# A decoder layer on 8 cores: projection order, scores, compression and weight tile places rearranged

## The chip, the cores and the metric

The kernel runs on the 8 cores of one Trainium2 chip, all of them at once and without exchange: each core makes 64 of the 512 tokens. The metric is the device time in microseconds of the slowest core; a lower time is better. TensorE is called PE here, its weight loads PEld, VectorE DVE, ScalarE ACT, GpSimd POOL, and the engine that issues most transfers SP.

## The reference

One decoder layer (`DEPTH = 1`) of width 1024 over 512 tokens, in float32:

```python
h = rmsnorm(x, attn_norm[i])
q, kc, vc, ks, vs, kw, vw, gate_logit = jnp.split(h @ w_in, splits, axis=-1)
...
k_cmp = compress(kc, ...); v_cmp = compress(vc, ...)   # gelu(blk @ w1) @ w2 on blocks of 32 tokens
...
o = gc[..., 0:1] * o_cmp + gc[..., 1:2] * o_sel + gc[..., 2:3] * o_win
...
x = x + y                                              # y = o @ w_out
x = x + conv_glu_mlp(rmsnorm(x, mlp_norm[i]), ...)     # up, causal width-3 conv, silu(g) * a, down
return rmsnorm(x, final_norm)
```

There are 16 query heads in 4 groups, and three branches (compressed, selected, window), each a softmax with a distance term. With 512 tokens the selected and the window branch see every earlier token, so both are plain causal attention with keys and values of their own.

## The kernel before

Each core sees a window of 512 tokens that ends with its own 64. Keys and values are made for the whole window (`T = 512`), queries and all that follows for the 64 own tokens, and also for the two tokens ahead of them (the halo, which the convolution needs). All weights come as 102 tiles of 128 x 1024 float32 (512 KB), which SP issues in one fixed order (L391); SP is a strict queue, and ahead of the issue of a tile stands a wait until the tile that lay in its place before is used. `slot_of` gives the place: 10 ring places, and 14 more (`LATE`) from tile 30 on, which lie where the projection's parts had been.

The order of every engine is written out by hand, with semaphores between the engines. PE's order is the skeleton:

1. **Projections of the window.** Weights and normed input are split in a high part (`wh`, `hT_h`, made by ACT) and a low part (`wl`, `hT_l`, made by DVE), and each product is made three times at full PE rate: `project`, L904 to L906, 24 products of 512 columns for a tile. Four tiles, one for each group, give keys and values for compression; for the first, PE waits ahead of each of the 8 input blocks until its low part is there. After three tiles stand thin sums for the norm (L935 to L939), after the fourth the row of norms (L944), then queries in full float32 (`own_tokens` L914, `halo_tokens` L921) and gates (L953, L954). Then follow four more tiles (keys of two branches) and four of V (L1060).
2. **Compression.** The first layer `w1` (L1087) takes 64 products with the weights stationary and 128 columns of blocks moving. Every third step carries a pair of score products (`scores`, L989) into the two banks `tr[0]` and `tr[1]`; DVE masks them (L738), ACT makes the exponentials (L527), POOL scales them (L462). Each pair waits until DVE has masked the last one.
3. **Probabilities.** After the compressed scores (L1045) PE turns the 16 wide score tiles and the small halo tile with 68 transposes (L1014), whose results DVE and ACT copy out in turn. Then come the products with V (L1106) and with the compressed values (L1109).
4. **W_out and the MLP.** `own_tokens` and `halo_tokens` with the 8 tiles of W_out, then six chunks of the up projection (`CHUNKS`): 16 products for the own tokens (L1162) and 32 for the halo (L1177) in a whole chunk, the last chunk being half as large. The transposes of a chunk stand in the middle of the next (`channels`), POOL begins its convolution (L473) and DVE ends it (L861). Then the down projection over 22 tiles (L1188), the last norm and the store.

PE counts as used a tile of the up projection when its halo products are done. In the page and the trace a float32 product is recorded as two PE instructions, one of the split products or a transpose as one.

## Time and profile before

| | us |
|---|---|
| median of 2 runs (lowest, highest) | 255.75 (255.38, 256.12) |
| the profiled execution | 255.9 |
| its span on core 1, the slowest; all cores | 254.1; 250.2 to 254.1 |
| PE busy | 239.7 (94%) |
| DVE, ACT, POOL busy | 97.8, 67.4, 56.8 |
| moved by DMA | 57.95 MB, mean 228 GB/s |

The span runs from the first to the last instruction of the slowest core; the profiled execution's own time is 1.8 us more. Busy PE includes pipelined time, and a PE at half its clock is just as busy. Times without another name are microseconds from the span's start on core 1.

### The profile page before, as it was taken

What the parts mean: (1) busy time and instruction counts of PE and PEld (TensorE: products, weight loads), DVE (VectorE), ACT (ScalarE), POOL (GpSimd) and SP (SyncE); (2) the same over time, 40 slices, a digit from 0 to 9 for tenths busy, and PEclk for the clock granted to TensorE, in tenths of its full rate; (3) what the DMA queues carried; (4) which work ended last, traced back from release to release, by engine and by line L of the source; (5) the groups of instructions that cost most, each with busy time, mean ns of one, the idle gap of its engine ahead of it and who ended that gap; (6) DMA issues with size and microseconds to landing.
All of it is one profiled execution on the core that took longest, in us unless ns stands there. A gap on an engine that the chain in (4) does not pass through costs nothing.

```text
span 254.1 us, 4076 instructions; the slowest of 8 cores (250.2 to 254.1 us)
## 1 busy us (share of the span) xinstructions
PE 239.7 (94%) x1658; PEld 147.5 (58%) x1658; DVE 97.8 (39%) x248; ACT 67.4 (27%) x131; POOL 56.8 (22%) x111
## 2 busy tenths in 40 slices
PE   8699999999999999997959999999999999999990
PEld 8478873578888887755749653434344443463330
DVE  3473626513453100556486500200345261547002
ACT  4469003084211103565313400101020203022001
POOL 3001070004960000225590000010505050452000
PEclk9859999979999999999997999999999999999996
DMA  6999980499934200999996000399999999999931
GB/s 181 262 307 292 320 303 14 110 281 295 351 111 157 86 0 0 295 285 315 324 321 281 0 3 0 129 266 374 310 333 337 333 333 337 300 303 338 346 147 41
DMA packets 16578, 57.95 MB, mean 228 GB/s; under 512 B 1840, under 2 KB 2480, under 8 KB 16560
## 3 DMA queue, kind: packets, MB, share of 16 engines
q1 hardware_dynamic: 15840, 56.50, 68.7%
q10 hardware_dynamic: 720, 1.20, 1.8%
q8 instruction: 13, 0.21, 0.4%
q14 instruction: 5, 0.04, 0.1%
HBM read 57.43 MB, written 0.26 MB: 227 GB/s over the span
## 4 chain that ended last, share of the span: by engine, by line
PE 61%; issue 20%; POOL 7%; DVE 4%; DMA 4%; ACT 1%; SPq 0%; POOLq 0%; DVEq 0%
PE bank L1060 9%; POOL conv L473 7%; PE bank L904 6%; PE bank L905 6%; PE bank L906 6%; PE bank L914 6%; PE bank L1087 5%; PE bank L1162 4%; DMA xT_s<-xT 4%; PE bank L989 3%; PE bank L1106 3%; PE bank L1014 3%; PE bank L921 3%; PE bank L1177 1%; PE bank L953 1%
## 5 line engine op out<-in xcount | busy, mean ns | idle before, releaser
L1162 PE MATMUL bank<-slot,hT 128*64 128x512 f32 (+1 forms) x192 | 40.7, 563 | 0.0
L904 PE MATMUL bank<-hT_h,wh 128*128 128x512 f32 x64 | 27.2, 425 | 2.7 <-DVE hT_l L679 2.7
L473 POOL TENSOR_SCALAR conv<-uT,vec 128x64 f32<-128x64 f32 x44 | 18.6, 438 | 43.1 <-ACT uT L522 43.1
L905 PE MATMUL bank<-hT_h,wl 128*128 128x512 f32 x64 | 26.6, 415 | 0.0
L906 PE MATMUL bank<-hT_l,wh 128*128 128x512 f32 x64 | 26.4, 413 | 0.0
L515 ACT ACTIVATE wh<-slot 128x1024 fp32r<-128x1024 f32 x12 | 12.7, 1056 | 45.8 <-DMA slot<-weights 26.9
L861 DVE SCALAR_TENSOR_TENSOR conv<-uT,vec,conv 128x64 f32<-128x64 f32 x88 | 21.1, 281 | 9.6 <-POOL conv L473 4.4
L1162 PEld LDWEIGHTS bank<-slot,hT 128*64 128x64 f32 x192 | 12.6, 136 | 20.9 <-issue 20.0
L666 DVE TENSOR_TENSOR wl<-slot,wh 128x1024 fp32r<-128x1024 f32 x12 | 15.6, 1302 | 23.0 <-ACT wh L515 23.0
L738 DVE CUSTOM_DVE_ANT_0 prob<-bank,bias 128x512 f32<-128x512 f32 (+1 forms) x17 | 11.1, 688 | 26.6 <-PE bank L989 24.0
L1177 PE MATMUL bank<-slot,hT2h 128*32 128x256 f32 (+1 forms) x384 | 20.3, 363 | 0.0
L1188 PE MATMUL bank<-slot,aT 128*64 128x512 f32 x88 | 19.3, 594 | 0.0
L1087 PEld LDWEIGHTS bank<-blk,slot 128*128 128x128 f32 x128 | 15.2, 191 | 7.0 <-issue 6.9
L456 POOL TENSOR_TENSOR blk<-c,vec 128x256 f32<-128x256 f32 x16 | 13.4, 872 | 23.9 <-PE bank L963 23.9
L1177 PEld LDWEIGHTS bank<-slot,hT2h 128*32 128x32 f32 x384 | 11.6, 110 | 10.4 <-issue 4.4
L429 POOL TENSOR_TENSOR rstd_tok<-meansq,half_pow 128x6 f32<-128x6 f32 (+2 forms) x3 | 2.6, 872 | 66.7 <-DVE meansq L840 37.4
L1087 PE MATMUL bank<-blk,slot 128*128 128x128 f32 x128 | 17.0, 282 | 0.0
L904 PEld LDWEIGHTS bank<-hT_h,wh 128*128 128x128 f32 x64 | 12.9, 202 | 6.5 <-issue 2.2
L440 POOL TENSOR_SCALAR bias<-tab 128x512 f32<-128x512 f32 (+1 forms) x9 | 6.5, 737 | 40.8 <-DVE mn L738 40.8
L527 ACT ACTIVATE prob<-prob,mn 128x512 f32<-128x512 f32 (+1 forms) x17 | 12.1, 714 | 13.1 <-DVE mn L738 13.1
L906 PEld LDWEIGHTS bank<-hT_l,wh 128*128 128x128 f32 x64 | 13.0, 203 | 2.9
L628 ACT ACTIVATE u_tok<-bank,u_factor 128x512 f32<-128x512 f32 (+1 forms) x6 | 3.9, 652 | 40.5 <-PE bank L1177 40.5
(172 smaller groups left out, 313.3 us busy)
## 6 DMA issues: line engine op xcount, KB each, us to landing
slot<-weights SPq DMA_DIRECT2D x102, 512.0 KB, 13.1
xT_s<-xT SPq DMA_DIRECT2D x4, 512.0 KB, 10.2
tab<-positions ACTq DMA_DIRECT2D x1, 673.5 KB, 12.3
x<-x_own SPq DMA_DIRECT2D x1, 256.0 KB, 8.6
fgain<-final_gain SPq DMA_DIRECT2D x1, 256.0 KB, 14.3
out<-result SPq DMA_DIRECT2D x1, 256.0 KB, 2.0
wg<-w_gate ACTq DMA_DIRECT2D x1, 192.0 KB, 9.7
w2k<-w_k ACTq DMA_DIRECT2D x1, 128.0 KB, 13.2
```

Source lines behind the costliest of these rows:

```text
L473: g_.tensor_scalar(conv[:, c % 2, side, b, :], uT[:, c % 2, side, b, HALO:Q], vec[:, V_TAP + 2 * 2 * FT + m:V_TAP + 2 * 2 * FT + m + 1], v ...
L666: v_.tensor_tensor(wl[:, r, :], slots[slot_of(SPLIT[i])[0]][:, :], wh[:, r, :].bitcast(F32), ALU.subtract).then_inc(dve_low, 1)
L861: v_.scalar_tensor_tensor(conv[:, c % 2, side, b, :], uT[:, c % 2, side, b, tap:tap + OWN], gain(V_TAP + tap * 2 * FT + m), conv[:, c % 2, ...
L904: t_.matmul(dst[:, :], wh[:, s, c], hT_h[:, k, :], start=(k == 0), stop=False)
L905: t_.matmul(dst[:, :], wl[:, s, c], hT_h[:, k, :], start=False, stop=False)
L906: m = t_.matmul(dst[:, :], wh[:, s, c], hT_l[:, k, :], start=False, stop=(k == KT - 1))
L914: m = t_.matmul(dst[OWN * z:OWN * z + OWN, :], h[:, HALO:Q], slots[slot_of(n)[0]][:, DH * z:DH * z + DH], start=first, stop=last)
L1060: m = t_.matmul(bank[t][:, :], h_[:, k, ts], w_[:, s, 512 * kk:512 * kk + 512], start=(k == 0 and h_ is hT_h and w_ is wh), stop=(k == KT ...
L1087: m = t_.matmul(bank[2 * c + h][:, 0:P], w, blk[:, c, m_, :, :].rearrange("p g n -> p (g n)"), start=(m_ == 0), stop=(m_ == CJ - 1))
L1162: t_.matmul(bank[c % 2][OWN * z:OWN * z + OWN, 0:w], hT2[:, k, :], side(k, z), start=(k == 0), stop=(k == KT - 1))
L1177: m = t_.matmul(bank[2 + c % 2][HTOK * q:HTOK * q + HTOK, 0:w // 2], hT2h[:, k, :], slots[slot_of(n)[0]][:, col + w // 2 * q:col + w // 2 ...
L1188: m = t_.matmul(sc[0][OWN * h:OWN * h + OWN, :], aT[:, f, :], slots[slot_of(N_DOWN + f)[0]][:, 512 * h:512 * h + 512], start=(f == 0), sto ...
```

## The change

It has these parts, in the order of the program:

- **Start.** The input is loaded in 8 blocks of 256 KB instead of 4 of 512 KB, and its first block is issued ahead of the weights. The weight tiles of the first projection are cut by input blocks (two blocks for all four groups in each) instead of by groups, and the first comes in two halves. `project_blocks` makes, for each input block, four products high by high, four with the low weights, then four with the low input, and waits for the low parts only ahead of those. `WARM` falls from 24 to 18.
- **Queries and gates.** The queries of the own tokens now stand ahead of the thin sums, the row of norms behind the halo queries. Gates take 8 products instead of 16. ACT issues its larger transfer (`tab`) after its squares and another weight split.
- **Scores.** Two pairs of scores stand in each of the four V tiles, over four banks instead of two, and the halo scores behind V.
- **Compression.** The blocks are stationary and 256 columns of `w1` move: 32 products instead of 64. The result is turned with two transposes a side (`turn_gel`). All 17 score tiles are transposed between the products of `w1` (`T_ORDER`, `W1_PLACES`). The compressed probabilities take 3 transposes instead of 9, and the first half of the products with V comes ahead of them.
- **Places.** `LATE` grows from 14 to 23: more buffers that are dead by then are used for tiles, in an order of their own (`tile_places`), and the waits of SP are written for each kind.
- **Halo of chunk 3.** The 32 halo products of the fourth chunk are taken from PE. DVE makes them with 16 instructions of 128x1024 (`halo_tiles`: 6 ahead of the convolution of chunk 0, 6 ahead of chunk 1, 4 ahead of chunk 2), and 8 products by a 0/1 matrix (`sum_halo`) add them over the partitions.
- **End.** The last three down tiles are summed in two banks by halves, so that adds, squares and the product with the gain start by halves.

The core of the diff:

```diff
+            x_block(0)
+            sp.dma_start(slots[0][:, 0:DH], w_d[0, :, 0:DH]).then_inc(first_in, 16)
+            sp.dma_start(slots[0][:, DH:D], w_d[0, :, DH:D]).then_inc(slot_in[0], 16)
+            x_block(1)
...
+                    if N_HALO <= before < N_HALO + KT:
+                        sp.wait_ge(halo_mult, HALO * (before - N_HALO + 1))
                 elif s == RING:
-                    wait_used(sp, N_V + 3)
+                    sp.wait_ge(blk_done, 4 * GROUPS)
+                elif s == RING + LATE_C2:
+                    wait_used(sp, N_V + 3)
+                elif s == RING + LATE_C2 + LATE_PARTS:
+                    sp.wait_ge(masked, PROBS)
+                elif s == RING + LATE_C2 + LATE_PARTS + LATE_KEYS:
+                    sp.wait_ge(tr_ready, SPAIRS)
...
+            def project_blocks(i):
+                s = (N_KCVC + i) % SPLIT_RING
+                for kk in range(2):
+                    k = 2 * i + kk
+                    def products(w_, h_):
+                        for g in range(GROUPS):
+                            c = slice((GROUPS * kk + g) * P, (GROUPS * kk + g + 1) * P)
+                            m = t_.matmul(bank[g][:, :], w_[:, s, c], h_[:, k, :], ...)
+                        return m
+                    pe.wait_ge(hT_h_done, k + 1)
+                    products(wh, hT_h)
...
+                    products(wl, hT_h)
+                    pe.wait_ge(hT_done, k + 1)
+                    m = products(wh, hT_l)
...
+                    if t == 1:
+                        scores(2 * i)
+                        scores(2 * i + 1)
+            halo_scores()
...
-                    for h in range(HH):
-                        w = slots[slot_of(n)[0]][:, m_ % 4 * HID + h * P:m_ % 4 * HID + h * P + P]
-                        m = t_.matmul(bank[2 * c + h][:, 0:P], w, blk[:, c, m_, :, :].rearrange("p g n -> p (g n)"), start=(m_ == 0), stop=(m_ == CJ - 1))
+                    w = slots[slot_of(n)[0]][:, m_ % 4 * HID:m_ % 4 * HID + HID]
+                    m = t_.matmul(bank[2 * c][:, 0:HID], blk[:, c, m_, :, :].rearrange("p g n -> p (g n)"), w, start=(m_ == 0), stop=(m_ == CJ - 1))
...
+            def halo_tiles(first, end):
+                for k in range(first, end):
+                    tile = slots[slot_of(N_HALO + k)[0]]
+                    wait_tile(dve, N_HALO + k)
+                    for t in range(HALO):
+                        if k == 0:
+                            v_.tensor_scalar(acc[:, t, :], tile[:, :], hT2h[:, k, t:t + 1], 1.0, ALU.mult, ALU.mult).then_inc(halo_mult, 1)
+                        else:
+                            dve.wait_ge(halo_mult, HALO * (k - 1) + t + 1)
+                            v_.scalar_tensor_tensor(acc[:, t, :], tile[:, :], hT2h[:, k, t:t + 1], acc[:, t, :], ALU.mult, ALU.add).then_inc(halo_mult, 1)
...
-                for k in range(KT):
+                for k in range(KT if c != DVE_CHUNK else 0):
```

**The order on PE at its start.** Before: the warm-up, then for each input block one product of each kind for one group.

```order
L927 MATMUL bank<-ones 128x128 x24
L904 MATMUL bank<-hT_h,wh 128x512
L905 MATMUL bank<-hT_h,wl 128x512
L906 MATMUL bank<-hT_l,wh 128x512
L904 MATMUL bank<-hT_h,wh 128x512
```

Now, at the same place:

```order
L1092 MATMUL bank<-ones 128x128 x18
L1056 MATMUL bank<-hT_h,wh 128x512 x4
L1056 MATMUL bank<-hT_h,wl 128x512 x4
L1056 MATMUL bank<-hT_l,wh 128x512 x4
L1056 MATMUL bank<-hT_h,wh 128x512 x4
```

An input block now feeds 12 products in a row, where it fed 3.

**The order on PE behind V.** Before: `w1` with the scores in it (`kT_72` and `kT_73` are the keys of the two branches, `blk` the blocks).

```order
L1060 MATMUL bank<-wl,hT_h 128x512
L1087 MATMUL bank<-blk,slot_117 128x128 x6
L989 MATMUL bank<-kT_72,qT 128x512 x2
L1087 MATMUL bank<-blk,slot_117 128x128 x2
L1087 MATMUL bank<-blk,slot_118 128x128 x4
L989 MATMUL bank<-kT_73,qT 128x512 x2
L1087 MATMUL bank<-blk,slot_118 128x128 x4
```

Now, from the last product of V on:

```order
L1242 MATMUL bank<-wl,hT_h 128x512
L1158 MATMUL bank<-kT_73,q_halo 32x512
L1158 MATMUL bank<-kT_74,q_halo 32x512
L1158 MATMUL bank<-kT_73,q_halo 32x512
L1158 MATMUL bank<-kT_74,q_halo 32x512
L1262 MATMUL bank<-slot_121,blk 128x256 x2
L1175 MATMUL bank<-ident,prob 128x128 x4
L1262 MATMUL bank<-slot_121,blk 128x256 x2
L1175 MATMUL bank<-ident,prob 128x128 x4
```

The scores have gone forward into V, and the transposes, which stood behind `w1`, have taken their place.

**The order on DVE at the first chunks of the up projection.** Before: the mean of squares, then the convolution of chunk 0 and its silu.

```order
L840 TENSOR_SCALAR meansq<-bank 128x2
L850 COPY uT<-bank 128x4x2 x2
L861 SCALAR_TENSOR_TENSOR conv<-uT,vec,conv 128x64 x16
L867 SCALAR_TENSOR_TENSOR th<-th,conv 128x256
L869 SCALAR_TENSOR_TENSOR aT<-th,conv 128x256
```

Now (`acc` holds the halo sums of chunk 3, `slot_` the weight tiles):

```order
L957 TENSOR_SCALAR meansq<-bank 128x2
L996 TENSOR_SCALAR acc<-slot_153,hT2h 128x1024 x2
L999 SCALAR_TENSOR_TENSOR acc<-slot_129,hT2h,acc 128x1024 x2
L999 SCALAR_TENSOR_TENSOR acc<-slot_130,hT2h,acc 128x1024 x2
L967 COPY uT<-bank 128x4x2 x2
L978 SCALAR_TENSOR_TENSOR conv<-uT,vec,conv 128x64 x16
L984 SCALAR_TENSOR_TENSOR th<-th,conv 128x256
L986 SCALAR_TENSOR_TENSOR aT<-th,conv 128x256
L999 SCALAR_TENSOR_TENSOR acc<-slot_131,hT2h,acc 128x1024 x2
```

Six wide instructions stand ahead of each of the first two convolutions.

## Rows read from the trace of the kernel before

**Rows 1.** The page: GB/s in 40 slices of 6.35 us.

```profile
GB/s 181 262 307 292 320 303 14 110 281 295 351 111 157 86 0 0 295 285 315 324 321 281 0 3 0 129 266 374 310 333 337 333 333 337 300 303 338 346 147 41
```

**Rows 2.** Windows, core 1: from:to, us, busy of each engine, PEclk, DMA share, GB/s.

```profile
10.25:37.43 27.18, 26.54 (x117) 21.35 (x118) 13.75 (x15) 11.16 (x17) 5.55 (x6) 0.87 0.98 304
37.43:52.64 15.21, 15.21 (x131) 6.99 (x130) 7.90 (x11) 3.61 (x5) 0.00 (x0) 0.98 0.33 85
52.64:77.25 24.61, 24.61 (x107) 20.32 (x108) 9.83 (x11) 9.98 (x17) 13.42 (x16) 0.94 0.81 268
77.25:99.01 21.76, 21.76 (x98) 18.02 (x98) 3.14 (x3) 4.18 (x5) 0.00 (x0) 1.00 0.16 53
99.01:127.30 28.29, 26.91 (x174) 18.09 (x173) 14.60 (x49) 14.07 (x36) 9.56 (x15) 1.00 0.90 276
127.30:152.49 25.19, 21.58 (x188) 16.41 (x189) 12.78 (x31) 6.89 (x15) 5.81 (x8) 0.93 0.41 149
163.82:248.00 84.18, 84.18 (x704) 34.48 (x703) 28.27 (x115) 11.72 (x26) 19.61 (x47) 1.00 0.95 313
```

**Rows 3.** Timeline of the start and the end: start us, us, engine, instruction, idle before.

```profile
5.19 1.06 ACT L515 ACTIVATE wh<-slot 128x1024 fp32r<-128x1024 f32 x1 [2.53 <-DMA slot<-weights]
10.25 0.47 PE L904 MATMUL bank<-hT_h,wh 128*128 128x512 f32 x1 [2.09 <-DVE hT_l L679]
...
246.55 0.14 PEld L1188 LDWEIGHTS bank<-slot,aT 128*64 128x64 f32 x2 [0.29 <-DMA slot<-weights]
...
248.77 0.63 ACT L653 ACTIVATE sq<-x 128x512 f32<-128x512 f32 x1 [14.11 <-DVE x L878]
```

**Rows 4.** The chain that ended last, in order of time: start us, us, what.

```profile
17.26 0.43 PE bank L904
...
18.55 0.23 PE bank L905
...
30.59 0.79 PE bank L935 x8
37.43 0.86 PE bank L944 x2
...
45.30 3.59 PE bank L921 x64
...
51.58 0.24 PE bank L953 x2
...
100.35 1.06 PE bank L989 x4
101.41 1.53 PE bank L1087 x12
...
133.54 3.29 PE bank L1014 x16
...
138.13 4.03 PE bank L1014 x36
...
192.32 3.34 POOL conv L473 x8
...
203.89 3.34 POOL conv L473 x8
```

**Rows 5.** Spans and granted clock of two of the cores.

```profile
core 1: 254.1 us, clock 0.965
core 2: 250.2 us, clock 0.998
```

**Rows 6.** Groups of instructions by line: count, busy us, mean ns, idle before.

```profile
L679 DVE SCALAR_TENSOR_TENSOR hT_l<-xT_s,vec,hT_h 128x512 fp32r<-128x512 f32 x8 | 5.6, 748 | 3.5 <-ACT hT_h L540 3.5
L540 ACT ACTIVATE hT_h<-xT_s,vec 128x512 fp32r<-128x512 f32 x8 | 5.3, 714 | 4.3 <-DMA xT_s<-xT 4.3
```

**Rows 7.** Line 666, the low weights: duration in ns, lowest, median, highest.

```profile
L666 DVE TENSOR_TENSOR wl<-slot,wh x12: 1219/1226/1669, 6.3 to 83.9; 128x1024 fp32r<-128x1024 f32 x12
```

**Rows 8.** Transfers: KB each, median us from issue to landing.

```profile
vec<-vectors ACTq DMA_DIRECT2D x1, 112.0 KB, 4.6
```

More of the change, by code:

```diff
@@ new lines, in weighted_compressed @@
+            def weighted_compressed(h):
+                for g in (2 * h, 2 * h + 1):
+                    r = slice(NC * g, NC * g + NC)
+                    m = t_.matmul(bank[h][half(g), 0:GQ], vc[r, :], pc_T[r, :], start=False, stop=True)
+                m.then_inc(o_ready, 1)
+            pe.wait_ge(pt_act, HALO_PLACE // 2 + 2)
+            pe.wait_ge(pt_dve, HALO_PLACE // 2)
+            pe.wait_ge(c_step, 3)
+            pe.wait_ge(v_done, TB)
+            for b in range(BRANCHES):
+                weighted(0, b)
@@ L1173, in _ @@
                     pe.wait_ge(hT2_done, 2)
-                for k in range(KT):
+                for k in range(KT if c != DVE_CHUNK else 0):
                     for q in range(4):
```

502 lines of the change are left out of this document (314 added, 188 removed).

## The prediction, made before the changed kernel was run

> **What bounds the kernel now.** I read the windows by stage first. PE is busy nearly without a break: 26.5 of 27.2 us in the first projection, all of the queries and of the keys, all of V, 26.9 of 28.3 us in the first layer of compression, and all of the 84.18 us of up and down projection [rows 2]. Only behind the compressed scores is it idle for long: 25.19 less 21.58 is 3.6 us. So the time is the sum of PE's work, of its start (first product at 10.25) and end, of about 5 us of waits, and of stretches in which its granted clock stood at the lower level, 1.2 GHz. Those show in the chain: a split product takes 0.43 us at 17.26 and 0.23 at 18.55 [rows 4], and 16 transposes take 3.29 us at 133.54, while 36 take 4.03 at 138.13. The reader is to see in the windows that the clock was low only in three of them (0.87, 0.94, 0.93): behind the wait at the start, behind the thin gate products, and behind the idle time ahead of the transposes. Core 2, whose clock was 0.998, ends 3.9 us ahead of core 1 with 0.965 [rows 5], so this is worth about that much.
>
> The second bound stands close behind. In the 84.18 us the DMA engines have a share of 0.95 at 313 GB/s [rows 2], and one of the last weight loads waits for its tile, at 246.55 [rows 3]. A faster PE would run into the weights there. Yet DMA stands still in slices 15, 16, 22, 24 and 25 and nearly so in 23 [rows 1], since no place is free.
>
> **Start (term A).** Before, 96 products begin at 10.25 and end with the window at 37.43; 1.2 us of it are the thin sums (0.79 in the chain for four of the ten, with the pause behind them), which now stand later. Now PE needs for its first four products one input block in its high part and half a tile. The gain vector is issued at 0.72 and takes 4.6 us to land [rows 8], so 5.3; the first 512 KB of weights had been split from 5.19 on [rows 3], and now 512 KB hold both the block and the half tile. ACT then takes 0.71 [rows 6] and half of 1.06 with some start-up, 0.6: PE begins at 6.6. From there each input block brings 12 products, 2.7 us at 0.227 (21.76 by 96, [rows 2]), and costs ACT 0.71 + 0.53, DVE 0.75 + 0.61 (half of [rows 7]), and DMA 512 KB, which is 1.7 us at the 304 GB/s of this window; so PE stays behind all three and has no cause to wait again. 6.6 + 21.8 + 0.4 for the first low part is 28.8, where it was 36.2: 7.4 less, if the clock stays up. What took it down on core 1 was the 2.09 us of idle time ahead of 10.25 and a second pause. The new first pause is 0.3 us (18 warm-up products end near 6.3). With all of the old penalty, 16 products at 0.43 instead of 0.23, 3.2 us, it is 4.2. I take **-6.2**, a little over a third of the penalty.
>
> **Queries, sums, gates (terms B and C).** 15.21 us before. Queries, halo and row stay as they are; the gates went from 0.234 each for 16 (3.74) to 8 of the same kind: -1.9, and KS waits about 0.2 more for ACT's copy of the row, which now comes late: **-1.7** (bounds -1.0 and -2.2). The squares, sums and roots have 7 us of own queries and 3.59 us of halo products [rows 4] as cover; DVE's sum ends near 29 and PE asks for it near 36. Behind the gates the products ran at 0.43 for 3 us on core 1, 1.5 us lost. With half as many thin products I take half: **-0.8** (0 to -1.8).
>
> **V to W_out (term D).** 75.2 us before (77.25 to 152.49). Scores only move: 8 pairs of 1.06 [rows 4]. A pair now comes every 3.8 us on average, over four banks, while before one came every 2.6 (100.35 with 101.41 behind it) over two; so DVE's masks keep up, and the 1.4 us of waits in the window from 99.01 go. First layer: 64 products at 1.53 by 6 = 0.255 are 16.3; 32 with 256 columns cost 0.43 each by the row of norms (0.86 for 512 columns, [rows 4]), 13.8, or 0.51, the price of two old ones, 16.3: -2.5, bound 0. The 68 transposes stay; the 16 slow ones cost 1.5 more than at 0.112 (4.03 by 36): -1.5, if PE has not been idle ahead of them, and now it has not. Between products of another kind each may cost 0.02 more: +1.2. Compressed transposes from 9 to 3, four new ones of the gelu: -0.1. Of the old 3.6 us of idle time a piece remains: the value side of the gelu waits behind the compressed softmax in DVE's queue. Before, softmax and gelu ran together from the compressed scores (done 1.3 us into the window at 127.30) to the first transpose at 133.54, 4.9 us. One behind the other, with a copy between, I count some 8 us (an estimate: the 4.9 and the gelu's and the copies' 3), and as cover 2.9 us of `w1` and transposes and 3.8 us of products with V, which is half of the work with V in the window. So a stall of 1.3, and 0.3 for the output copies: -3.6 + 1.6 = -2.0. Sum: -1.4 - 2.5 - 1.5 + 1.2 - 0.1 - 2.0 = **-6.3** (bounds -2.3 and -8.5).
>
> **Halo of chunk 3 (term E).** PE loses 32 products, 3.59 us as in the halo rows [rows 4], and gets 8 of the same width, 0.9: -2.7. DVE gets 16 instructions of 1024 elements; the nearest row is the low weights, 1.23 us in the median, 1.67 at most [rows 7], and the 512-column form of the same operation took 0.75 [rows 6]; I take 1.25. Let U be the start of the up projection; a chunk has a pitch of 11.57 (192.32 to 203.89, [rows 4]), and DVE has 5.1 us of other work in it (28.27 by 5.5). The first six lie in idle time (U+6.5 to U+14; the convolution starts at U+16.2). The next six start behind the silu at U+24.1 and end at U+31.6, convolution and silu to U+37.9, the last four to U+42.9; PE wants the sum at U+44.6. So 1.7 us of slack, and POOL's convolution (3.34 us for 8, [rows 4]) runs at the same time. The low weights took 1.67 instead of 1.22 where POOL was busy with blocks. I put half of the full cost of that (below) in: -2.7 + 1.4 = **-1.3** (bounds -2.7 and +1.5).
>
> The Trainium skill has a rule against this part (SBUF — State Buffer, Who interferes with whom): a VectorE instruction with two inputs in SBUF and a GpSimd instruction that reads SBUF shut each other out for a whole instruction. The trace's 1.67 against 1.22 agrees with it. By that rule POOL and DVE would queue over 3.3 us in each of two batches, which costs 2.6 + 1.8 us, less the slack 2.8 us; by the median row alone nothing.
>
> **End (term F).** 248.0 to 254.1. The add and the square go over half the columns (0.69 to 0.43, and 0.63, [rows 3], to about 0.45), and the product with the gain is made ahead: **-0.7** (-0.3 to -1.3).
>
> **Places.** At no cost or gain of their own, but the cover of all the rest: PE's last stretch shrinks to some 81.5 us, while its 26.3 MB at 313 GB/s need 84. With 9 more tiles ahead (4.7 MB, 15 us) DMA ends about 12 us before PE. They do get there: between the end of V (near 100) and the halo part of W_out (near 146) lie 46 us, the 27 tiles that may then be issued need 45 us at 313 GB/s, and the waits of SP fall due in their order (V, masks, transposes, `w1`).
>
> **Sum.** -6.2 - 1.7 - 0.8 - 6.3 - 1.3 - 0.7 = -17.0. Against the profiled execution, 254.1 - 17.0 = 237.1 for the span, and with the 1.8 us around it 238.9; that execution's own 255.9 is 0.15 above the median, so 238.7.
>
> **The rivals.**
> - *DVE late with the halo tiles.* With the full queueing on POOL the sum comes 2.8 us late, and the silu and convolution behind it push the next chunk too: E is +1.5, 241.5. For it speaks 1.67 us in rows 7, against it that the first batch lies in idle time.
> - *The waits move instead of going.* PE's order is fixed, and between V and W_out it now waits on copies, scaled rows and the gelu at 20 places. If the 5 us of idle time before stay in other places: 243.7. Against it: POOL begins to scale when eight tiles have their sums, in the third V tile, some 10 us ahead of the first transpose.
> - *The change doesn't do what it says for the supply.* If the new places are not filled, the last stretch needs 84 us again: 241.2.
> - *Clock.* If the thin transposes and the waits in `w1` bring 1.2 GHz for two stretches of 3 us each, and the start keeps its penalty: +2 and +3, 243.7.
> - *Slower than before.* One mechanism: DVE becomes the bound in the up projection. With x us for each of the 16 instructions, the sum is ready at U + 23 + 16x; PE waits from x = 1.35 on, with every convolution in line, and the 17 us are eaten up at about x = 2.5, where the time would be 256; slower by 2% from x = 2.7. The nearest row has 1.23, its highest 1.67: this is unlikely.
>
> **How the numbers follow.** Chances: the forecast 0.55; DVE late 0.14; waits moved 0.14; supply 0.05; clock 0.07; slower by DVE 0.02; faster than all of this, with every term at its favourable end (-22.9, 232.9), 0.03. The predicted time is **238.7 us**. The forecast's own range, with terms halfway to their bounds, is 235 to 241.5. The range for 8 in 10 reaches over the rivals up to 246 (all waits moved and the clock as well, in part), and down to **233**, where all terms reach their ends. About 2% is what a measurement of this kernel can tell from no change: 250.6 or less is 0.94, within 2% 0.04, slower 0.02.
>
> **What would show it.** First product at 6.6 and end of the first projection near 29 (A); the first product of V near 68 to 70 instead of 77 (B, C); W_out near 139 instead of 152.5 (D), with PE idle for less than 3 us in between and PEclk 1.00; a chunk 3 of 8.9 us where the others have 11.6, with no wait ahead of `sum_halo` above 1.5 us (E); no weight load that waits for DMA from U on. A PE clock of 0.5 in the first 20 us, over 4 us of idle time between V and W_out, or halo instructions of 1.7 us would make the forecast wrong.

## The result and the profile after

| | kernel before | changed kernel |
|---|---|---|
| timed median of this comparison | 255.65 us (10) | 259.51 us (11) |
| lowest and highest | 254.54 to 276.78 | 258.76 to 269.15 |
| profiled execution | 255.9 us | 237.33 us |
| same two kernels on another chip (e5) | 254.91 us | 234.73 us |

The ratio of this comparison is 1.015, with a 95% interval of 1.011 to 1.019, so the two kernels differ by less than 2% in it. The prediction was 238.7 us in a range of 233 to 246, so it was wrong. The profiled execution of the same kernel took 237.33 us, and the other chip gave a ratio of 0.921 (0.9196 to 0.9224). In 27 of the 41 executions of the changed kernel on the first six chips one or more pairs of neighbouring cores (0 and 1, 2 and 3, ...) had a mean granted clock near 0.88 and a span near 257 us (up to 267 in one execution), while the other cores of the same execution took 232 to 236 us. Of 53 executions of the kernel before on the same chips 52 took 253.8 to 256.4 us; one took 276.78, and the clocks of its cores are not on record. (Nor is the first comparison's chip; it is counted as one of its own.) Two questions follow: what the change is worth on a core without this, and what brings it on.

First a core without it. The windows by stage of the changed kernel, core 2, with the columns of [rows 2]; the stages are start, projection and own queries; keys; V with all scores; `w1` with the transposes; the products with V; up and down projection (sums to gates, W_out and the end lie between and behind these rows):

```profile
7.40:38.50 31.10, 28.99 (x127) 19.60 (x125) 15.01 (x14) 12.06 (x18) 1.90 (x1) 1.00 0.92 267
45.50:71.10 25.60, 25.12 (x124) 21.02 (x123) 16.57 (x20) 12.26 (x19) 16.19 (x20) 1.00 0.92 298
71.10:101.60 30.50, 30.50 (x130) 20.08 (x131) 13.60 (x37) 14.38 (x33) 8.77 (x13) 1.00 0.33 112
101.60:127.20 25.60, 25.60 (x169) 20.82 (x168) 12.37 (x34) 8.23 (x18) 6.04 (x9) 1.00 0.90 273
127.20:137.30 10.10, 9.98 (x96) 5.57 (x97) 4.80 (x17) 1.74 (x5) 0.00 (x0) 1.00 1.01 341
148.00:229.00 81.00, 81.00 (x671) 33.40 (x665) 46.62 (x132) 11.94 (x26) 29.45 (x47) 1.00 0.82 271
```

PE is busy nearly without a break in each of them but the first, and its granted clock is 1.00 in all. In the last of them DMA has a share of 0.82 where it had 0.95 [rows 2]. The page's transfer rates show that the weights end ahead of PE, in slice 37 of 40, and that the standstills of [rows 1] in the middle are shorter:

```profile
GB/s 158 241 238 228 298 295 201 184 291 342 327 263 156 0 245 203 0 83 279 305 310 346 340 330 355 315 310 330 340 332 319 361 333 297 325 310 207 0 0 45
```

The start, from the timeline (start us, us, engine, instruction, idle before), answers to [rows 3]:

```profile
4.67 0.72 ACT L618 ACTIVATE hT_h<-xT_s,vec 128x512 fp32r<-128x512 f32 x1 [2.02 <-DMA vec<-vectors]
5.93 0.63 ACT L621 ACTIVATE wh<-slot 128x512 fp32r<-128x512 f32 x1 [0.54 <-DMA slot<-weights]
7.41 1.17 PE L1056 MATMUL bank<-hT_h,wh 128*128 128x512 f32 x4
```

The chain that ended last, in order of time (start us, us, what), answers to [rows 4]. It shows the queries waiting for a weight tile, `w1` with its transposes, the gelu's turn and the way to W_out and U:

```profile
22.41 16.10 DMA slot<-weights
...
71.10 2.72 PE bank L1242 x12
...
104.53 0.44 PE bank L1175 x4
104.96 0.87 PE bank L1262 x4
...
130.93 0.38 PE bank L1188 x2
131.34 0.43 DVE gel L878
131.82 0.43 PE bank L1202 x16
...
137.29 7.02 PE bank L1079 x32
...
148.62 3.58 PE bank L1361 x16
...
177.13 7.19 POOL conv L553 x8
```

Two of PE's waits (what waited for what: us in total, times, longest):

```profile
PE bank L1079 <- DMA slot<-weights: 1.7, 2, 1.5
PE bank L1041 <- DVE c L805: 0.5, 1, 0.5
```

Now a core with it. No trace of the first comparison has one; the same kernel's trace in e6_control has. First the spans and clocks of its cores 0 to 2, then windows of core 0 (columns as above):

```profile
core 0: 256.9 us, clock 0.879
core 1: 257.0 us, clock 0.880
core 2: 233.1 us, clock 0.999
```

```profile
36.10:42.00 5.90, 5.90 (x90) 3.76 (x88) 2.42 (x3) 0.00 (x0) 4.13 (x3) 1.00 0.83 259
42.40:43.00 0.60, 0.60 (x7) 0.60 (x6) 0.17 (x1) 0.60 (x2) 0.60 (x2) 0.83 1.13 362
44.30:71.00 26.70, 26.70 (x106) 22.34 (x107) 14.70 (x18) 9.97 (x17) 13.44 (x16) 0.81 0.73 241
120.00:170.00 50.00, 49.93 (x322) 27.56 (x321) 16.09 (x46) 7.00 (x19) 0.00 (x0) 0.81 0.85 272
202.20:203.00 0.80, 0.80 (x22) 0.48 (x16) 0.57 (x2) 0.00 (x0) 0.80 (x3) 1.00 0.88 200
```

So the granted clock is 1.00 up to 42.4 us, 0.81 without a break up to about 202, and 1.00 again behind it, while core 2 keeps 1.00. PE is busy nearly throughout, so no wait causes the 24 us between the two cores. Two products of the keys, from the timeline of core 0, are 0.26 us apart:

```profile
44.68 0.43 PE L1042 MATMUL bank<-hT_h,wl 128*128 128x512 f32 x1
44.94 0.43 PE L1043 MATMUL bank<-hT_l,wh 128*128 128x512 f32 x1
```

Outside of the stretch twelve of them take 2.72 us (V, in the chain above), 0.227 each, so these split products take 15% more. Full float32 products lose more: the 16 of W_out for the own tokens (32 recorded instructions) take 22% longer on core 0 than on core 2. From the timelines of core 0 and of core 2:

```profile
149.31 8.63 PE L1079 MATMUL bank<-slot,oT 128*64 128x512 f32 x32
```

```profile
134.74 7.09 PE L1079 MATMUL bank<-slot,oT 128*64 128x512 f32 x32
```

In all, core 0 spends the 159.6 us of the stretch on work for which core 2 takes about 135 (an estimate: the spans differ by 23.8 us, and core 0 was 1.0 us ahead when the stretch began).

### The profile page after: what moved, and what is told of

Same layout as the page of the kernel before. It is cut to its first block, busy times and chain, and to the rows that moved or that the text cites. A ratio compares the mean times of both kernels' runs of the same rounds, so it can differ in the third digit from the quotient of the medians.

```text
span 235.5 us, 3885 instructions; the slowest of 8 cores (231.7 to 235.5 us)
## 1 busy us (share of the span) xinstructions
PE 227.2 (96%) x1530; PEld 136.4 (58%) x1530; DVE 118.4 (50%) x274; ACT 67.3 (29%) x133; POOL 66.8 (28%) x114
## 4 chain that ended last, share of the span: by engine, by line
PE 52%; issue 16%; DMA 13%; POOL 11%; SPq 2%; DVE 2%; ACT 1%; POOLq 0%; DVEq 0%; ACTq 0%
POOL conv L553 11%; PE bank L1242 10%; DMA slot<-weights 7%; DMA xT_s<-xT 7%; PE bank L1262 6%; PE bank L1361 5%; PE bank L1079 3%; PE bank L1150 3%; PE bank L1041 3%; PE bank L1272 3%; PE bank L1175 3%; PE bank L1043 3%; PE bank L1042 3%; PE bank L1086 3%; SPq L464 2%
## 5 line engine op out<-in xcount | busy, mean ns | idle before, releaser
L553 POOL TENSOR_SCALAR conv<-uT,vec 128x64 f32<-128x64 f32 x44 | 25.8, 604 | 30.7 <-ACT uT L602 30.7
L595 ACT ACTIVATE wh<-slot 128x1024 fp32r<-128x1024 f32 x11 | 11.6, 1058 | 35.4 <-DMA slot<-weights 18.7
L1262 PE MATMUL bank<-slot,blk 128*128 128x256 f32 x64 | 17.3, 385 | 0.0
L999 DVE SCALAR_TENSOR_TENSOR acc<-slot,hT2h,acc 128x1024 f32<-128x1024 f32 x14 | 17.0, 1276 | 0.0
L1392 PE MATMUL bank<-slot,aT 128*64 128x512 f32 x76 | 16.7, 595 | 0.0
L1380 PE MATMUL bank<-slot,hT2h 128*32 128x256 f32 (+1 forms) x320 | 16.6, 359 | 0.0
L1041 PE MATMUL bank<-hT_h,wh 128*128 128x512 f32 x32 | 12.7, 396 | 0.5 <-DVE c L805 0.5
L1242 PE MATMUL bank<-wh,hT_h 128*128 128x512 f32 x32 | 12.9, 404 | 0.0
L542 POOL TENSOR_SCALAR prob<-prob,rs 128x512 f32<-128x512 f32 (+1 forms) x17 | 11.4, 694 | 5.3 <-DVE rs L852 5.3
L1242 PE MATMUL bank<-wh,hT_l 128*128 128x512 f32 x32 | 12.5, 390 | 0.0
L1043 PE MATMUL bank<-hT_l,wh 128*128 128x512 f32 x32 | 12.5, 390 | 0.0
```

Source lines behind the costliest of these rows:

```text
L553: g_.tensor_scalar(conv[:, c % 2, side, b, :], uT[:, c % 2, side, b, HALO:Q], vec[:, V_TAP + 2 * 2 * FT + m:V_TAP + 2 * 2 * FT + m + 1], v ...
L999: v_.scalar_tensor_tensor(acc[:, t, :], tile[:, :], hT2h[:, k, t:t + 1], acc[:, t, :], ALU.mult, ALU.add).then_inc(halo_mult, 1)
L1041: t_.matmul(dst[:, :], wh[:, s, c], hT_h[:, k, :], start=(k == 0), stop=False)
L1043: m = t_.matmul(dst[:, :], wh[:, s, c], hT_l[:, k, :], start=False, stop=(k == KT - 1))
L1242: m = t_.matmul(bank[t][:, :], h_[:, k, ts], w_[:, s, 512 * kk:512 * kk + 512], start=(k == 0 and h_ is hT_h and w_ is wh), stop=(k == KT ...
L1262: m = t_.matmul(bank[2 * c][:, 0:HID], blk[:, c, m_, :, :].rearrange("p g n -> p (g n)"), w, start=(m_ == 0), stop=(m_ == CJ - 1))
```

## The experiments

What the runs had to settle changed as they came. e0 to e1 price the halo part and look for the first run's long cores; e2 to e4 add a pause or undo a part; from e5 on all is about the stretch at 0.81. The number of executions with at least one pair of cores in such a stretch is given as "3 of 4". A control of the same chip stands beside each, since chips differ.

**The changed kernel again, on another chip.**

> The changed kernel unchanged, to see where the time between its undisturbed span (about 235.5 us) and its median (259.5 us) lies. Theory A (PE's own density): on the long cores the granted clock is at 1.2 GHz for one closed stretch, about 60 us by (1 - 0.88) x 257 us / 0.5, at the same place of the program in each, and the rest of the span is as in the undisturbed execution; median 259 us. Theory B (scattered falls behind waits, as in the kernel before): many short stretches at the lower level, each behind an idle time of PE. Theory C (not the clock: transfers slower, memory shared by two cores): the clock is only a symptom and PE shows waits for weight tiles.

235.53 us median (234.56 to 259.32), against 254.93; 0.921 (0.919 to 0.924). 2 of 5 executions had such pairs. The theory of long times at half clock that this expectation holds falls with the windows above: the level is 0.81, and the stretch is one.

**The halo of chunk 3 back on PE** (same chip).

```diff
-DVE_TILES = {0: (0, 3), 1: (3, 6), 2: (6, 8)}
+DVE_TILES = {}
...
-                for k in range(KT if c != DVE_CHUNK else 0):
+                for k in range(KT):
```

The waits and the `sum_halo` products that belong to the part go with it.

> One part undone: the 32 halo products of chunk 3 are on PE again, VectorE's 16 wide instructions and the 8 summing products are gone. By PE's work alone 2.7 us more than the changed kernel in an undisturbed execution (about 240 us). Theory H (VectorE's wide instructions beside PE at full rate bring the lower clock): the median falls to about 240 to 243 us. Theory A (PE's density alone): the long cores stay, median 259 to 262 us.

Ratio 0.933 (0.930 to 0.937) where the changed kernel has 0.921, and 237.38 and 238.54 us where it has 234.56 to 235.53: the part is worth about 3 us. 1 of 4 executions had a stretch; the fourth took 241.49, with one core of 239.7 us whose clock was at the lower level from 14 to 17 us. POOL's convolution, by line (duration in ns: lowest, median, highest), first of the changed kernel, then of this one:

```profile
L553 POOL TENSOR_SCALAR conv<-uT,vec x44: 393/442/3299, 165.6 to 215.0; 128x64 f32<-128x64 f32 x44
```

```profile
L550 POOL TENSOR_SCALAR conv<-uT,vec x44: 387/440/648, 162.5 to 214.5; 128x64 f32<-128x64 f32 x44
```

With the halo tiles on DVE one convolution takes 3.3 us where none takes over 0.65 without them, and two batches of eight take 7.19 and 6.5 us in the timeline of POOL instead of 3.35. But PE has no wait for it.

**Control on a third chip, and three edits there.**

> The changed kernel again, as the control of the three beside it: 235.5 us where no core holds a lower granted clock, 259 us where one pair of cores does.

258.93 us median (234.96 to 259.44) against 255.36: a stretch in 5 of 6 executions; the one without took 234.96.

A wait of PE ahead of `w1`, for all probabilities that POOL scales:

```diff
             halo_scores()
+            pe.wait_ge(p_scaled, 11)
```

> One added wait: between V with its scores and the first layer of compression PE waits until 11 score tiles are scaled, some 4.5 us of idle time. By work alone 3 to 4.5 us more than the control (239 us). Theory A (a long stretch of PE without a pause lets a pair of cores fall to a lower granted clock): far fewer executions with long cores than the control, median 239 us. Theory S (the event is decided at the start of the program): as many as in the control, 4 us above it.

Stretch in 3 of 4; the other execution took 242.38 us, 7.4 more than the control's and not the 3 to 4.5 expected: PE stood still for 3.2 us, and its clock was then at the lower level for 3 us more (core 2). The first product held back until four input blocks are split:

```diff
-WARM = 18
+WARM = 24
...
+            pe.wait_ge(hT_done, 4)
             for i in range(GROUPS):
                 project_blocks(i)
```

> Start only: 24 warm-up products as before, and PE waits for the low part of the fourth input block, so that its first product comes near 11 us with an idle time of 2 to 3 us ahead, as in the kernel before. By work alone 0 to 3.6 us more than the control (if the queries wait for their tiles anyway, next to nothing). Theory A: long cores as in the control. Theory S: they go.

Stretch in 6 of 6, 267.9 us. Its cores without one took 240 to 243 us, 8 us more than the control's and not the 0 to 3.6 expected: the first product came near 14 us, behind 5.8 us of idle time, and the granted clock was at the lower level from 11.6 to 18.3 us (core 4), which gives this window a mean of 0.66:

```profile
15.00:20.00 5.00, 5.00 (x16) 3.96 (x16) 2.64 (x3) 2.29 (x4) 0.00 (x0) 0.66 0.84 265
```

The scores taken out of V and put behind it, with DVE's masks in one row:

```diff
-            masks(0, 2)
             lows(i_v + 3)
-            masks(2, 10)
+            masks(0, 10)
...
-                    if t == 1:
-                        scores(2 * i)
-                        scores(2 * i + 1)
+            for i in range(SPAIRS):
+                scores(i)
             halo_scores()
```

> Scores taken out of V and put in a row behind it. PE's work stays the same; masks come every 0.69 + 0.08 us and bound the row, so 8 pairs take 11 to 12 us instead of 8.5, and the first scaled tiles come later: 3 to 8 us more than the control (239 to 243 us). Theory P (PE in split products together with masks and exponentials on the other engines is what takes the clock down): fewer long cores. Theories A and S: as many as in the control.

Stretch in 4 of 5; without it 237.48 us, 2.5 more than the control (expected: 3 to 8). Two of these traces hold the stretch, and it begins ahead of every part that e1, e2 and e4 touch. Windows of core 0, of e2 and then of e3:

```profile
42.60:43.00 0.40, 0.40 (x4) 0.23 (x3) 0.00 (x0) 0.03 (x1) 0.40 (x1) 0.99 1.00 205
43.00:43.40 0.40, 0.40 (x5) 0.40 (x5) 0.00 (x0) 0.40 (x1) 0.40 (x2) 0.81 0.84 246
```

```profile
50.80:51.20 0.40, 0.40 (x4) 0.27 (x3) 0.00 (x0) 0.07 (x1) 0.40 (x2) 0.95 1.40 297
51.20:51.60 0.40, 0.40 (x5) 0.40 (x5) 0.00 (x0) 0.40 (x1) 0.40 (x1) 0.81 1.57 174
```

Both times the row of norms, which starts at 41.8 and near 49.8 us, had just been made, and the gates ran. This pointed at the order around the queries.

**The order around the queries, on a fourth chip.**

> The changed kernel again, as a control on this chip. What is looked for from here on: in the kernels so far some pairs of cores ran for about 160 us at a granted clock of 0.81 (seen in the traces of e2 and e3, from 0.7 to 1.3 us behind the start of the product that makes the row of norms, L1110), and the execution then took about 24 us longer. Expected: 234 to 236 us where no pair has such a stretch, 258 to 260 us where one has, in one half or more of the executions.

234.73 us (234.59 to 235.01), no stretch in 4. The thin sums behind the second query tile and the row ahead of the halo queries:

```diff
             for k in range(KT):
                 own_tokens(N_Q + k, tr[0], hq[:, k, P - Q:P], k == 0, k == KT - 1)
+                if k == 1:
+                    pe.wait_ge(const_ready, 3)
+                    pe.wait_ge(sq_added, 3)
...
+            pe.wait_ge(diag_done, 1)
+            t_.matmul(sc[1][:, :], ones[:, :], diag, start=True, stop=True).then_inc(row_ready, 1)
-            pe.wait_ge(const_ready, 3)
-            pe.wait_ge(sq_added, 3)
...
             for k in range(KT):
                 halo_tokens(N_Q + k, tr[1], hq[:, k, P - Q:P], k == 0, k == KT - 1)
-            pe.wait_ge(diag_done, 1)
-            t_.matmul(sc[1][:, :], ones[:, :], diag, start=True, stop=True).then_inc(row_ready, 1)
```

> Undoes the order around the queries: the thin sums stand behind the queries' second tile and the row of norms ahead of the halo's queries, where it follows 64-column products and not 32-column ones. Theory A, the stretch is triggered by the row's full-width product straight behind the halo's narrow queries: no stretch in any execution, 234 to 237 us in all. Theory B, it is triggered by how much TensorE has done since the start (the new start gives it no pause before 45 us), whatever the order: stretches as often as in the control, 258 to 260 us, beginning at the same time of about 42 to 43 us.

Stretch in 3 of 6; without it 234.4 to 235.9 us. So it does not keep the stretch away. Only the row, behind the gates:

```diff
             pe.wait_ge(diag_done, 1)
-            t_.matmul(sc[1][:, :], ones[:, :], diag, start=True, stop=True).then_inc(row_ready, 1)
             pe.wait_ge(wg_in, 16)
...
             m.then_inc(gate_ready, 1)
+            t_.matmul(sc[1][:, :], ones[:, :], diag, start=True, stop=True).then_inc(row_ready, 1)
```

> Moves only the row of norms from behind the halo's queries to behind the gates. Theory A: the row no longer follows the halo's queries but 48-column products of gates; stretches either vanish or begin some 2 us later with the row. Theory B: stretches as often as in the control. Undisturbed executions are up to 2 us longer than the control, since the row of norms is made 2 us later and the first keys wait for it.

Stretch in 1 of 4; without it 238.1 to 238.8, 3.5 us more (expected: up to 2): PE waits 2.2 us for DVE ahead of the keys, and its clock is then at the lower level from 46.2 to 49.6 us (core 0). The kernel before, with the changed kernel's order there:

```diff
             for g in range(GROUPS):
                 project(N_KCVC + g, bank[g])
-                if g == GROUPS - 2:
...
-                if g == GROUPS - 1:
...
             for k in range(KT):
                 own_tokens(N_Q + k, tr[0], hq[:, k, :], k == 0, k == KT - 1)
+            pe.wait_ge(const_ready, 3)
+            pe.wait_ge(sq_added, 3)
...
             for k in range(KT):
                 halo_tokens(N_Q + k, tr[1], hq[:, k, :], k == 0, k == KT - 1)
+            pe.wait_ge(diag_done, 1)
+            t_.matmul(sc[1][:, :], ones[:, :], diag, start=True, stop=True).then_inc(row_ready, 1)
```

> The kernel before with the changed kernel's order around the queries and nothing else of the change: own queries, thin sums, halo queries, row of norms, gates. Theory A: this part alone brings stretches at a clock of 0.81 to the kernel before as well, executions of 275 to 280 us in one half of them. Theory B: its start still has pauses on TensorE, so no stretches, and the time is that of the kernel before, 254 to 258 us.

257.69 us, ratio 1.011 (1.009 to 1.012), and 278.42 in 1 of 4. The row behind the halo's queries as the trigger (theory A) falls with e5_row_first. The single stretch in e5_before_queries settles nothing.

**How dense the start is, on a fifth chip.**

> The changed kernel as a control on this chip. 234 to 236 us where no pair of cores has the 160-us stretch at a granted clock of 0.81, 258 to 260 us where one has; how often depends on the chip as much as on the kernel so far (11 of 12 executions on one chip, 2 of 5, 5 of 6 and 0 of 4 on others).

258.87 us, stretch in 7 of 8. Thin products between the projection tiles:

```diff
                 project_blocks(i)
+                for _ in range(8):
+                    t_.matmul(tr[1][:, 0:1], ones[:, :], ones[:, 0:1], start=True, stop=True)
```

> The changed kernel with eight products of one column (about 1 us, nearly no load) behind each of the four projection tiles. Theory B (about 35 us of wide products without a break bring the stretch on): fewer stretches than in the control or none, at a price of 2 to 4 us, 237 to 239 us undisturbed. Theory C (the stretch comes by chance, at a rate that is the chip's and the program's whole load, not the first 40 us'): as many executions of 260 to 263 us as the control has of 258 to 260.

266.61 us, stretch in all 6, on up to all four pairs; cores without it took 239 to 241, 7 more than the control's and not the 2 to 4 expected, as each of the four breaks took 1.8 us. The breaks don't keep it away, which is against theory B. Their trace is the most telling one. Its timeline, then its windows, core 2:

```profile
33.99 1.84 PE L1096 MATMUL bank<-ones 128*128 128x1 f32 x16
35.76 7.46 PE L1079 MATMUL bank<-slot,hq 128*64 128x512 f32 x32
43.14 1.23 PE L1103 MATMUL bank<-ones,sq 128*128 128x1 f32 x8
```

```profile
40.80:41.00 0.20, 0.20 (x4) 0.04 (x2) 0.00 (x0) 0.00 (x0) 0.00 (x0) 1.00 0.00 0
41.00:41.20 0.20, 0.20 (x4) 0.10 (x2) 0.00 (x0) 0.00 (x0) 0.00 (x0) 0.89 0.00 0
41.20:41.60 0.40, 0.40 (x4) 0.14 (x2) 0.00 (x0) 0.00 (x0) 0.00 (x0) 0.81 0.00 0
```

The clock falls in the middle of the own queries, with DVE, ACT, POOL and DMA all at rest. So no instruction behind the own queries, no other engine and no transfer at that moment sets it off. The kernel before with a dense start:

```diff
-WARM = 24
+WARM = 72
...
+            pe.wait_ge(hT_done, KT)
+            pe.wait_ge(wh_done, 1)
             for g in range(GROUPS):
                 project(N_KCVC + g, bank[g])
```

> The kernel before with its start made dense: TensorE waits until the whole input is split (about 16.6 us; 72 warm-up products of 128 columns fill the time in place of 24) and then runs the projection without a pause. Theory B: stretches at 0.81 appear in the kernel before, executions of 278 to 290 us, as often as in the control. Theory C: it stays free of them as the kernel before is, 256 to 262 us.

261.81 us (261.7 to 261.95), no stretch in 4, on a chip where the changed kernel had it in 7 of 8. This is against theory B too: PE is busy without a pause from 3.7 to 58 us here (core 2), and the clock stays at 1.00.

**Order of the products or order of the queries, on a sixth chip.**

> The changed kernel as a control on this chip: 234 to 236 us without, 258 to 260 us with a 160-us stretch at a granted clock of 0.81 on a pair of cores.

237.66 us (235.17 to 259.42), stretch in 2 of 6. The projection's products of one bank in turn (high, low, high). The first product then needs the low part as well, and 30 warm-up products fill the time:

```diff
-WARM = 18
+WARM = 30
...
-                    products(wh, hT_h)
...
-                    products(wl, hT_h)
...
-                    m = products(wh, hT_l)
+                    for g in range(GROUPS):
+                        c = slice((GROUPS * kk + g) * P, (GROUPS * kk + g + 1) * P)
+                        t_.matmul(bank[g][:, :], wh[:, s, c], hT_h[:, k, :], start=(k == 0), stop=False)
+                        t_.matmul(bank[g][:, :], wl[:, s, c], hT_h[:, k, :], start=False, stop=False)
+                        m = t_.matmul(bank[g][:, :], wh[:, s, c], hT_l[:, k, :], start=False, stop=(k == KT - 1))
```

> The changed kernel with the projection's products in the order of the kernel before as far as its tiles allow: for each row block and group the high, the low and the high product one after the other in one bank, not four high products over four banks, then four low ones. The start is about 2 us later (the first product needs the low part too; 30 warm-up products instead of 18 fill the time). Theory D, the block order of the first 22 us of products is what brings the stretch on: none here, 236 to 239 us in all executions while the control has some of 259. Theory E, it is the order around the queries: as often as in the control, 260 to 263 us.

261.48 us, stretch in 6 of 8, 237.04 and 237.37 without: theory D falls. The two edits to the kernel before, dense start and new order of the queries, together:

> e6_before_dense (the kernel before with a dense start, four executions without a stretch) with the changed kernel's order behind the projection: own queries, thin sums, halo queries, row of norms, gates. Theory E: executions with a stretch, 280 to 290 us, as often as in the control. Theory D: none, 261 to 265 us.

284.77 us (263.63 to 285.23), stretch in 6 of 7. Its windows, core 2:

```profile
53.10:53.90 0.80, 0.80 (x6) 0.30 (x2) 0.67 (x1) 0.00 (x0) 0.80 (x1) 1.00 1.12 210
53.90:54.30 0.40, 0.37 (x1) 0.00 (x0) 0.00 (x0) 0.00 (x0) 0.40 (x2) 0.93 0.91 195
54.90:60.00 5.10, 5.04 (x36) 3.84 (x37) 4.80 (x7) 3.42 (x7) 0.68 (x2) 0.81 0.91 249
```

So this kernel, the one before with its denser start and the changed kernel's order of five blocks of products, has the changed kernel's stretch; with the dense start and the old order it had none (0 of 4, though on another chip). This is theory E's result.

The five traces with the stretch have two things in common that don't depend on the edit (us; read from windows of 0.1 us):

| run, core | first split product | clock leaves 1.00 | is back at 1.00 | PE runs as it falls |
|---|---|---|---|---|
| e2_pause_w1, 0 | 7.7 | 43.0 | 202.0 | gates |
| e3_start_late, 0 | 14.6 | 51.1 | 210.4 | gates |
| e6_control, 0 | 7.1 | 42.4 | 202.0 | gates |
| e6_thin_breaks, 2 | 6.6 | 41.0 | 200.3 | own queries |
| e7_before_dense_queries, 2 | 19.3 | 54.1 | 213.0 | behind the row |

On all 18 cores with it the stretch begins 33.6 to 37.5 us behind the first split product, whatever PE runs there, and lasts 158.7 to 159.7 us, whatever the kernel does meanwhile: in e2 PE even stands still for 3.2 us within it, its clock goes to the lower level and back to 0.81, and it still lasts 159.0 us. Its end is thus not set by what PE does then.

**The whole old order in the changed kernel, on a seventh chip.**

```diff
-            for k in range(KT):
-                own_tokens(N_Q + k, tr[0], hq[:, k, P - Q:P], k == 0, k == KT - 1)
             pe.wait_ge(const_ready, 3)
             pe.wait_ge(sq_added, 3)
...
+            for _ in range(24):
+                t_.matmul(tr[1][:, 0:P], ones[:, :], ones[:, :], start=True, stop=True)
+            pe.wait_ge(diag_done, 1)
+            t_.matmul(sc[1][:, :], ones[:, :], diag, start=True, stop=True).then_inc(row_ready, 1)
+            for k in range(KT):
+                own_tokens(N_Q + k, tr[0], hq[:, k, P - Q:P], k == 0, k == KT - 1)
             for k in range(KT):
                 halo_tokens(N_Q + k, tr[1], hq[:, k, P - Q:P], k == 0, k == KT - 1)
-            pe.wait_ge(diag_done, 1)
-            t_.matmul(sc[1][:, :], ones[:, :], diag, start=True, stop=True).then_inc(row_ready, 1)
```

> The changed kernel as a control on this chip: 234 to 236 us without, 258 to 260 us with a 160-us stretch at a granted clock of 0.81 on a pair of cores; so far such a stretch came in 27 of 40 executions of this kernel.

> The changed kernel with the order of the kernel before around the queries: thin sums, row of norms, own queries, halo queries, gates. The sums can't start before the squares are added (about 30.4 us) and the row waits for DVE and POOL (about 3 us, filled with 24 narrow products so that TensorE does not stand still), so it costs about 4 to 5 us. Theory E, the stretch needs the own queries straight behind the projection: no stretch, 238 to 241 us in all executions. Theory F, the order matters only together with the rest of the program ahead of it: stretches as often as in the control, 263 to 266 us.

247.06 and 251.15 us, where the kernel before took 263.88 on this chip. It did not decide: on this chip both traces have short stretches at 0.81 on every core and no long one, and the kernel before, of which no trace is kept here, has mean clocks of 0.92 to 0.96 on cores 4 to 7. On cores 4 to 7 of the two traces the short stretches have one length as well, 15.2 us in each of the eight measured (the first of the control's core 6 from 15.8 to 31.0). A window of that core:

```profile
20.00:30.00 10.00, 10.00 (x39) 8.33 (x39) 6.45 (x4) 3.49 (x7) 1.16 (x1) 0.81 1.01 336
```

What it shows is the price: the old order costs the changed kernel some 4 us (251.15 less 247.06; expected: 4 to 5). (The expectation of the control counts 40 executions; there were 41.) No version beat the changed kernel.

## Why the prediction was wrong, by its steps

**The step that failed** is the one on the clock. The working lets the granted clock fall only behind PE's own pauses and thin products and only to 1.2 GHz (the penalties in A, C and D), so it lets the clock of the changed kernel stay at 1.00 once these are gone, and the rival "Clock" prices only stretches of 3 us at 1.2 GHz, with a chance of 0.07. What the runs showed is another level and another length: 0.81 for about 160 us, on pairs of cores whose PE is hardly ever idle, worth 24 us. That is more than all terms together, which are 17. Every rival asked what PE waits for, and none what the clock does when it waits for nothing. The trace of before had no stretch at 0.81 in it, so its rows gave no price; one execution of 276.78 us in ten suggests only behind the prediction that the kernel before can fall into one too.

The Trainium skill, on the page TensorE: Matmul & The Clock Gate, in "Seeing it yourself", tells of a peak-current limiter that takes a die to 13/16 of the clock once three of its cores run dense matmuls, and for as long as the load lasts. The level agrees with the 0.81 of the traces. The rest doesn't: here single pairs of a die fall and the other pair keeps 1.00 (e6_control, cores 0 and 1 against core 2), under the same load, and the clock rises again at 202 us, in the up projection, where PE is as busy as before; the lengths of 159 and 15.2 us don't follow the load. Had the rule been taken as a rival for the whole kernel, it would have been right about the level only; the clock near 1.00 of the kernel before, with PE busy for 94% of its span, seemed to speak against it.

On cores without the stretch the same working can be read term by term. The profiled execution took 237.33 us where 238.7 was forecast, but that is in part luck: A to C brought 2.5 us less than their terms, D 2.7 and E 1.3 more.

- **A, the start.** The first product came at 7.41, not 6.6, but not for want of data: both its inputs were split by 6.56. The 18 warm-up products, said to end at 6.3, ran past 7.4 on this core, with a median of 421 ns. Core 1 of the kernel before had a median of 275 for them, but its core 2 had 421 too, so it differs by core and not by kernel (duration in ns, lowest, median, highest; first and last start):

```profile
L1092 PE MATMUL bank<-ones x36: 274/421/582, 1.0 to 7.4; 128*128 128x128 f32 x36
```

  The projection ended at 30.4 (predicted 28.8), and the queries then waited 1.7 us for tiles: transfers ran at 158 to 241 GB/s in the first four slices, where the kernel before had 181 to 307 [rows 1]. "PE has no cause to wait again" held for the projection only. V began at 71.10, 6.2 us ahead of the 77.25 of [rows 2], where A, B and C promised 8.7. It depends on the core: where the queries had no such wait (core 2 of e6_control) V began at 68.5, as forecast, and the span was 233.1.
- **B and C.** The keys' wait for the row's copy is 0.5 us (0.2 was counted), and the clock behind them stayed at 1.00.
- **D, undervalued.** From V to W_out it is 137.29 - 71.10 = 66.2 us: 9.0 less than 75.2, where 6.3 was forecast and -8.5 was the bound. Two sizes were off. The transposes between products cost 0.44 for four, 0.11 each, without the 0.02 that made +1.2. The gelu's value side made PE idle for 0.5 us (131.31 to 131.82 in the chain) and not 1.3. The two make up 2.0 of the 2.7 us; the rest isn't assigned.
- **E, undervalued.** It is worth about 3 us (e1), not 1.3; from the start of the up projection to the last product it is 81.6 us instead of 84.2. POOL does wait: a convolution took 3299 ns where [rows 4] has 3.34 us for eight. This agrees with the Trainium skill's rule (SBUF — State Buffer, Who interferes with whom), but VectorE lost nothing by it. And it hides: the DVE instructions took 1.276 us each, the last began at 191.1, and `sum_halo` began at 193.19, 0.8 us behind its end. The 1.4 us put in for it were not due, as PE doesn't wait for POOL there.
- **F and places.** From the last product's end at 230.2 it is 5.3 us to the end of the span, where it was 6.1: -0.8, and from U on there is no wait for a tile: the cover of 12 us was there as forecast.
- **Two slips in the working** change nothing: in [rows 1] DMA stands still in slices 15, 16, 23 and 25 and nearly so in 24 (slice 22 has 281 GB/s), and the terms at their favourable ends add up to -23.9, not -22.9.

Of the listed signs, 6.6, the 29 of the projection's end, 68 to 70 (both on the profiled core) and "PEclk 1.00" missed (the last one on some cores only), and W_out near 139 (137.3), under 3 us of idle time and the missing tile waits came true.

**What stays open.** Shown is that the new order around the queries, in the kernel before with a dense start, goes with the stretch in 6 of 7 executions, and the old order in none of 4. Two chips lie between them, so the step from one to the other is not beyond doubt; the rates of the controls there were 7 of 8 (where the old order had none) and 2 of 6 (where the new one had 6 of 7), which speaks for it. Not shown is that this order alone does it in the changed kernel: part of it undone (e5_row_first) left 3 of 6, and the run with all of it undone met a chip without the long stretch. In e6_thin_breaks the clock fell while the own queries still ran, so of the new order only those queries straight behind the projection can have mattered there. Why the order matters isn't known; the 18 cores on which the clock fell share that PE had been without a pause since its first split product (three of them had one of at most 0.9 us near 10 us), most of the time with wide products, and the 34 to 37 us since then. That the new order brings the stretch in the changed kernel is thus argued and not shown. Nor do the runs say why it comes by pairs, or what sets its length.

## What to carry to other kernels

When a change takes away the last pauses of TensorE, read the granted clock of every core and of several executions, not the page of one: a profile at 1.00 can belong to a kernel that runs at 0.88 on two of eight cores most of the time, and the slowest core is the metric. Put a rival into the forecast for it, priced by its length (24 us for a stretch of 160 here). And where work moves to an engine off the critical path, ask who waits for the slowed neighbour before charging its loss.

## What the runs showed of the hardware

- The granted clock has a level of 0.81 beside the two others. It came to both cores of a pair within 0.3 us (core 0 at 42.4, core 1 at 42.2 in e6_control), lasted 158.7 to 159.7 us on 18 cores of five kernels with spans of 257 to 280 us, and left the other cores alone. On the seventh chip its length was 15.2 us instead in the eight measured on cores 4 and 6, and 3 to 6 us on cores 0 to 3.
- It made a split product of 512 columns 15% slower (0.26 against 0.227 us), and the float32 products of W_out 22% (8.63 against 7.09 us for 32 instructions).
- Chips differ: a stretch in 11 of 12 executions of the changed kernel on the first, in 2 of 5, 5 of 6, 0 of 4, 7 of 8 and 2 of 6 on others, and on a seventh only short stretches.
- Waits for tiles in a busy stretch (1.6 and 0.2 us) can cost the clock as well. In e7_control core 3 waited for a query tile, and its clock stood at the lower level from 38.3 to 45.1 us; its span was 238.0 us where the other cores had 231 to 233 (windows of core 3):

```profile
30.00:38.20 8.20, 6.36 (x30) 1.83 (x28) 0.32 (x1) 0.00 (x0) 0.00 (x0) 1.00 0.81 286
38.20:43.00 4.80, 4.80 (x40) 2.92 (x40) 0.16 (x1) 1.06 (x1) 0.94 (x1) 0.51 0.34 95
```
